# A two-layer trunk with a mixture of experts: step sizes on their own semaphore, u columns first, last expert pair in pieces

### Which function is being tuned?

```python
for l in range(2):                                  # x is 256 x 1024
    h = rms_norm(x, norm1_g[l])
    u, q, k, v, g_ssm, g_attn = split(h @ w_in[l])  # 512, 512, 512, 512, 1024, 1024 columns
    y_ssm = s5_branch(u, a_re, a_im, log_dt, ...)   # dt = exp(log_dt): the step sizes
    y_attn = attention(q, k, v) @ w_attn[l]
    x = x + (sigmoid(g_ssm) * y_ssm + sigmoid(g_attn) * y_attn) @ w_out[l]
    h2 = rms_norm(x, norm2_g[l])
    # each token: best of 4 groups, then best 2 of its 8 experts (32 experts in all)
    x = x + sum over the token's experts e of
            weight * (silu(h2 @ gate[e]) * (h2 @ up[e])) @ w_down[e]
```

### Which lines change?

It does three things. The step sizes of `log_dt` signal `dt_in` instead of `rows_in`; only VectorE's `setup_first` waits for it. In layer 0 the first 512 columns of `w_in` (u) for both halves of the contraction are loaded ahead of the next 512 (q), with semaphores of their own. In the last unit of each layer the h=1 weights come in pieces of 2, 1 and 1 chunks and the down weights in two pieces of 2 chunks, each piece with its own semaphore; the down matmuls run in the order of the pieces; and the next layer's vectors are transposed before h=1, into another bank.

```diff
-    rows_in, setup_in = signal("rows_in", 6 * 16), signal("setup_in", 6 * 16)
+    rows_in, setup_in, dt_in = signal("rows_in", 5 * 16), signal("setup_in", 6 * 16), signal("dt_in", 16)
+    first_u = [signal(f"first_u{i}", 16) for i in range(2)]
+    tail_in = [signal(f"tail_in{n}", 2 * 16) for n in range(5)]
...
+                for i in range(2):
+                    sp.dma_start(wide_slot(i)[:, :, 0:512], flat(win_d[one_layer, :, 4 * i:4 * i + 4, 0:512])).then_inc(first_u[i], 16)
+                for i in range(2):
+                    sp.dma_start(wide_slot(i)[:, :, 512:D], flat(win_d[one_layer, :, 4 * i:4 * i + 4, 512:D])).then_inc(landed[i], 16)
...
+            for e in range(2):
+                load_expert(e, duo_first + e)
+            sp.wait_ge(unit_used, at(unit_used, l, 3 * (UNITS - 2) + 2))
+            for n, (a, b) in enumerate(((0, 2), (2, 3), (3, 4))):
                 for e in range(2):
-                    load_expert(TRIO * part + e, l * EXPERTS + TRIO * (UNITS - 1) + e)
+                    load_piece(n, TRIO + e, duo_first + e, a, b)
+            sp.wait_ge(unit_used, at(unit_used, l, 3 * (UNITS - 2) + 3))
+            for n, (a, b) in enumerate(((0, 2), (2, 4))):
+                for e in range(2):
+                    load_piece(3 + n, 2 * TRIO + e, duo_first + e, a, b)
...
                 for k in range(KC):
                     pe.wait_ge(hT_ready, at(hT_ready, l, k + 1))
-                    if k % 4 == 0:
+                    if k % 4 == 0 and l:
                         weights(k // 4, 0)
+                    elif k % 4 == 0:
+                        pe.wait_ge(first_u[k // 4], 16)
...
+                    if h and last and l < DEPTH - 1:
+                        setup_vectors(l + 1)
                     for k in range(4 * h, 4 * h + 4):
+                        if last and k in (4, 6, 7):
+                            tail((4, 6, 7).index(k))
...
-                if last and l < DEPTH - 1:
-                    setup_vectors(l + 1)
+                if last:
+                    if l < DEPTH - 1:
+                        pe.wait_ge(vec_ready, at(vec_ready, l + 1, 1))
+                    tail(3)
+                    for c in range(2):
+                        for half in range(2):
+                            down(c, half)
+                    tail(4)
+                    for half in range(2):
+                        for c in range(2, 4):
+                            down(c, half)
...
-            put(log_dt, ssm_log_dt[one].to_broadcast([P, GROUPS]))
+            act.dma_start(log_dt, ssm_log_dt[one].to_broadcast([P, GROUPS])).then_inc(dt_in, 16)
...
+            if l < DEPTH - 1:
+                take_vectors(l + 1)
             weigh(main, U, lane_weight[:, :, U], 4)
             activate(main, U)
             leave_back(main, U)
-            if l < DEPTH - 1:
-                take_vectors(l + 1)
```

More of the change, by code:

```diff
@@ L329, in trunk @@
     layer_in, gain_in = signal("layer_in", 4 * 16), signal("gain_in", 16)
-    rows_in, setup_in = signal("rows_in", 6 * 16), signal("setup_in", 6 * 16)
+    rows_in, setup_in, dt_in = signal("rows_in", 5 * 16), signal("setup_in", 6 * 16), signal("dt_in", 16)
+    first_u = [signal(f"first_u{i}", 16) for i in range(2)]
     front_loads = [3, 3, 3, 2, 0, 0, 0, 0, 0, 1, 1]
-    unit_loads = [UNITS - (i % TRIO == 2) for i in range(RING)] + [0, 0]
+    unit_loads = [UNITS - (i % TRIO == 2 or i >= TRIO) for i in range(RING)] + [0, 0]
     landed = [signal(f"landed{i}", 16 * (front_loads[i] + unit_loads[i])) for i in range(RING + 2)]
+    tail_in = [signal(f"tail_in{n}", 2 * 16) for n in range(5)]
     ov_landed = signal("ov_landed", 16 * 6 * OV_PAIRS)
@@ L447, in _ @@
                 sp.wait_ge(unit_used, at(unit_used, l, -2))
-            load_rows(0, win_d, 0, U0)
-            load_rows(1, win_d, 4, U0)
+            if l:
+                load_rows(0, win_d, 0, U0)
+                load_rows(1, win_d, 4, U0)
+            else:
+                for i in range(2):
+                    sp.dma_start(wide_slot(i)[:, :, 0:512], flat(win_d[one_layer, :, 4 * i:4 * i + 4, 0:512])).then_inc(first_u[i], 16)
+                for i in range(2):
+                    sp.dma_start(wide_slot(i)[:, :, 512:D], flat(win_d[one_layer, :, 4 * i:4 * i + 4, 512:D])).then_inc(landed[i], 16)
             for r, b in enumerate((ssm_b_re, ssm_b_im)):
@@ L522, in _, with load_piece @@
                         load_expert(TRIO * part + e, l * EXPERTS + u * TRIO + e)
-            for part in range(3):
-                sp.wait_ge(unit_used, at(unit_used, l, 3 * (UNITS - 2) + part + 1))
-                sp.sem_inc(settled, 1)
-                for e in range(2):
-                    load_expert(TRIO * part + e, l * EXPERTS + TRIO * (UNITS - 1) + e)
+            def load_piece(n, i, index, a, b):
+                sp.dma_start(wide_slot(i)[:, a:b], expert_part(index, i)[:, a:b]).then_inc(tail_in[n], 16)
+            duo_first = l * EXPERTS + TRIO * (UNITS - 1)
+            sp.wait_ge(unit_used, at(unit_used, l, 3 * (UNITS - 2) + 1))
+            sp.sem_inc(settled, 1)
+            for e in range(2):
+                load_expert(e, duo_first + e)
+            sp.wait_ge(unit_used, at(unit_used, l, 3 * (UNITS - 2) + 2))
+            sp.sem_inc(settled, 1)
+            for n, (a, b) in enumerate(((0, 2), (2, 3), (3, 4))):
+                for e in range(2):
+                    load_piece(n, TRIO + e, duo_first + e, a, b)
+            sp.wait_ge(unit_used, at(unit_used, l, 3 * (UNITS - 2) + 3))
+            sp.sem_inc(settled, 1)
+            for n, (a, b) in enumerate(((0, 2), (2, 4))):
+                for e in range(2):
+                    load_piece(3 + n, 2 * TRIO + e, duo_first + e, a, b)
         for half in range(2):
@@ L553, in setup_vectors @@
             pe.sem_inc(settled, 1)
-            pe.transpose(ps[:, 0 if n else 7, 0:N_VEC], rows[0:N_VEC, :],
+            pe.transpose(ps[:, 3 if n else 7, 0:N_VEC], rows[0:N_VEC, :],
                          const("ident")[0:N_VEC, 0:N_VEC]).then_inc(vec_mm, 1)
@@ L615, in project_qkv @@
                 for k in range(KC):
-                    if which == "k" and k % 4 == 0:
+                    if which in "qk" and k % 4 == 0:
                         weights(slot + k // 4, 0)
@@ L910, in unit, with tail @@
             def unit(i, experts, lane_cols, first=False, last=False):
+                def tail(n):
+                    pe.wait_ge(tail_in[n], at(tail_in[n], l, 2 * 16))
                 for h in range(2):
                     pe.wait_ge(main["xT"], at(main["xT"], l, 2 * i + (h + 1)))
-                    for e in range(experts):
-                        slot = TRIO * h + e
-                        pe.wait_ge(landed[slot], at(landed[slot], l, (i + 1) * 16 + 16 * front_loads[slot]))
+                    if h and last and l < DEPTH - 1:
+                        setup_vectors(l + 1)
+                    if not (h and last):
+                        for e in range(experts):
+                            slot = TRIO * h + e
+                            pe.wait_ge(landed[slot], at(landed[slot], l, (i + 1) * 16 + 16 * front_loads[slot]))
                     for k in range(4 * h, 4 * h + 4):
+                        if last and k in (4, 6, 7):
+                            tail((4, 6, 7).index(k))
                         for half in range(2):
@@ L928, in unit, with down @@
                     pe.wait_ge(main["xT"], at(main["xT"], l, 2 * i + 4))
-                if last and l < DEPTH - 1:
-                    setup_vectors(l + 1)
[L931 to L940, removed]
+                def down(c, half):
+                    for n in range(4):
+                        r = slice(LANE * n, LANE * (n + 1))
+                        mm = pe.matmul(ps[r, 2 + half], ffT[:, c, r], lane_cols(n, 2 * TRIO, c, half),
+                                       start=(c == 0), stop=(c == 3), skip_group_check=True)
+                    if c == 3:
+                        mm.then_inc(unit_used if half else main["y0_mm"], 1)
+                if last:
[9 more added lines that the diff above has]
+                            down(c, half)
+                else:
+                    for e in range(experts):
+                        slot = 2 * TRIO + e
+                        pe.wait_ge(landed[slot], at(landed[slot], l, (i + 1) * 16 + 16 * front_loads[slot]))
+                    for half in range(2):
+                        for c in range(4):
+                            down(c, half)
                 scatter(main, i, first, last)
@@ L1277, in take_vectors @@
             ve.wait_ge(vec_mm, at(vec_mm, n, 1))
-            ve.tensor_copy(vec, ps[:, 0 if n else 7, 0:N_VEC]).then_inc(vec_ready, 1)
+            ve.tensor_copy(vec, ps[:, 3 if n else 7, 0:N_VEC]).then_inc(vec_ready, 1)
             ve.wait_ge(vec_ready, at(vec_ready, n, 1))
         def setup_first(n, S):
-            ve.wait_ge(rows_in, at(rows_in, n, per[rows_in.name]))
+            ve.wait_ge(dt_in, at(dt_in, n, 16))
```

### What did one profiled run look like?

The page is one execution under the profiler, slowest core; times in us unless marked ns, Lnnn a source line. Parts: engine busy times, 40 slices in busy tenths (PEclk is TensorE's granted clock), DMA queues, the critical chain, the costliest instruction groups (busy, mean ns, idle before and its releaser), DMA issues.

```text
span 1445.9 us, 18363 instructions
## 1 busy us (share of the span) xinstructions
PE 1177.0 (81%) x7370; PEld 534.4 (37%) x7371; DVE 437.0 (30%) x873; ACT 159.6 (11%) x313; POOL 188.0 (13%) x250
## 2 busy tenths in 40 slices
PE   6988899778877768777899879997876877768787
PEld 5444544433322223222264445453422322223232
DVE  5789422311110101110087892214101110011111
ACT  1310311200000000000014013112000000000000
POOL 2657400000000000000034772000000000000000
PEclk9999899899898989998999989997999898889889
DMA  8323097099999999999945023863999999999995
GB/s 297 122 117 117 22 385 291 34 429 426 428 428 428 428 428 431 428 429 428 417 143 206 27 117 126 325 247 124 427 427 429 428 429 429 428 428 428 429 429 245
DMA packets 57822, 462.16 MB, mean 320 GB/s; under 512 B 19912, under 2 KB 20016, under 8 KB 32176
## 3 DMA queue, kind: packets, MB, share of 16 engines
q1 hardware_dynamic: 56992, 461.44, 76.8%
q10 hardware_dynamic: 784, 0.09, 0.0%
HBM read 460.47 MB, written 1.05 MB: 319 GB/s over the span
## 4 chain that ended last, share of the span: by engine, by line
DMA 40%; PE 39%; DVE 9%; POOL 6%; issue 2%; ACT 2%; SPq 1%; ACTq 0%; DVEq 0%; POOLq 0%
DMA pool_all<-in_w_gate_up_dram 40%; PE ps L921 15%; POOL pool_all L1906 5%; PE ps L766 4%; PE ps L790 4%; DVE pool_all L1421 3%; PE ps L619 3%; PE ps L938 2%; PE ps L734 2%; PE ps L748 2%; PE ps L882 2%; SPq L441 1%; PE ps L905 1%; PE ps L595 1%; PE ps L707 1%
## 5 line engine op out<-in xcount | busy, mean ns | idle before, releaser
L921 PE MATMUL ps<-pool_all 128*32 128x512 f32 (+1 forms) x2816 | 368.3, 684 | 155.9 <-DMA pool_all<-in_w_gate_up_dram 155.9
L921 PEld LDWEIGHTS ps<-pool_all 128*32 128x32 f32 x2816 | 97.4, 124 | 422.0 <-issue 421.5
L1654 DVE SCALAR_TENSOR_TENSOR pool_all<-pool_all,ps 128x512 f32<-128x512 f32 x22 | 15.1, 687 | 552.2 <-ACT pool_all L1190 552.2
L938 PE MATMUL ps<-pool_all 128*32 128x512 f32 (+1 forms) x1408 | 159.5, 606 | 22.2 <-DMA pool_all<-in_w_down_dram 15.7
L734 PE MATMUL ps<-pool_all,hT 128*128 128x512 f32 x256 | 117.2, 612 | 0.0
L882 PE MATMUL ps<-pool_all,hT 128*128 128x128 f32 x704 | 91.8, 293 | 13.8 <-issue 9.0
L882 PEld LDWEIGHTS ps<-pool_all,hT 128*128 128x128 f32 x704 | 87.7, 206 | 30.6 <-issue 30.4
L938 PEld LDWEIGHTS ps<-pool_all 128*32 128x32 f32 x1408 | 45.4, 112 | 121.6 <-issue 120.8
L1190 ACT ACTIVATE pool_all<-ps 128x512 f32<-128x512 f32 x22 | 13.1, 597 | 692.1 <-PE ps L921 692.1
L1906 POOL TENSOR_TENSOR pool_all<-pool_all 128x512 f32<-128x512 f32 x64 | 79.8, 1279 | 38.8 <-DVE pool_all L1421 38.8
L619 PE MATMUL ps<-pool_all,hT 128*128 128x512 f32 x192 | 82.7, 592 | 0.0
(11 more groups left out here) (252 smaller groups left out, 972.5 us busy)
## 6 DMA issues: line engine op xcount, KB each, us to landing
pool_all<-in_w_gate_up_dram SPq DMA_DIRECT2D x128, 2048.0 KB, 26.2
pool_all<-in_w_down_dram SPq DMA_DIRECT2D x64, 2048.0 KB, 27.5
pool_all<-in_w_in_dram SPq DMA_DIRECT2D x16, 2048.0 KB, 12.2
pool_all<-in_w_glu_dram SPq DMA_DIRECT2D x4, 2048.0 KB, 11.1
pool_all<-in_w_out_dram SPq DMA_DIRECT2D x4, 2048.0 KB, 20.3
pool_all<-in_w_attn_dram SPq DMA_DIRECT2D x2, 2048.0 KB, 7.5
xs<-in_x_dram SPq DMA_DIRECT2D x1, 1024.0 KB, 5.0
out_dram<-xs SPq DMA_DIRECT2D x2, 512.0 KB, 2.8
```

The lines of the kernel that those rows point to most:

```text
L921: mm = pe.matmul(ps[r, half], xT[:, k, r], lane_cols(n, TRIO * h, k % 4, half), start=(k == 0), stop=(k == KC - 1), skip_group_check=True)
L938: mm = pe.matmul(ps[r, 2 + half], ffT[:, c, r], lane_cols(n, 2 * TRIO, c, half), start=(c == 0), stop=(c == 3), skip_group_check=True)
```

### How long did it take before?

| what | value |
|---|---|
| time, median of 3 runs | 1448.22 us |
| the profiled execution: its own time / its span | 1447.74 us / 1445.9 us |
| mean granted TensorE clock | 0.919 |
| busy: TensorE, VectorE, ScalarE, GpSimd | 81%, 30%, 11%, 13% |
| chain that ended last: DMA, TensorE, VectorE, GpSimd | 40%, 39%, 9%, 6% |
| read from HBM | 460.47 MB, 319 GB/s over the span, 426 to 431 GB/s in most slices of the expert units |

### What was predicted before the run?

It took the bound to be the path setting the end: TensorE's start through q, k, v, the expert stream and the last units. 3.4 + 1.8 + 1.4 = 6.6 us gave 1441.6 us, between 1438 and 1446 us.

### What happened to the run time?

New time over old: 0.9952, so close to no change.

The changed kernel takes 1442.07 us (median of 6 runs, 1440.06 to 1444.38) against 1448.43 us of the kernel before beside it: 6.4 us less, a ratio of 0.9952 with a 95% interval of 0.9938 to 0.9967. The profiled execution took 1440.06 us with a span of 1438.2 us, 7.7 us less than the profiled one of before, which is a little more than the medians differ by, as 1440.06 us is also the shortest of the six runs.

What follows compares the result with a forecast made beforehand.

Steps and rivals of the forecast that it cites:

- The start: At kernel start, the first transpose needlessly waits for step sizes; u could begin up to 3.9 us earlier, about 3.4 us counted.
- whole slots would then hold u up: At u's start, waiting for whole 2 MB slots would delay u; loading the u columns ahead, half of that, removes this wait.
- The way to slower that the prediction named: Half rows of `w_in` at half speed: k's columns some 10 us later, TensorE stopped about 6 us, about 1451 us; slower: 0.06.
- The start passes through the expert stream whole: From u through q, k, v into the expert stream, the earlier start reaches the end whole: about 3.4 us.
- The last unit can lose only its idle time: Last unit of each layer: only idle time before h=1 goes, 1.77 us and 1.39 us; the 7.07 us of h=1 stay.
- The split of the down weights gives nothing of its own: Last units: ScalarE's copy releases the down matmuls; the split only keeps 1.4 us from becoming a wait for the last weights.
- The moved transpose of the vectors: In the last units, transposing the vectors before h=1 costs at one place what it saves at the other.

### Why the prediction came out right, and which of its steps were off

The main cause of the measured 6.4 us (1448.43 to 1442.07 us) is in two parts of about the same size: TensorE begins u, the first projection, about 3.4 us earlier and this goes through to the end, and the last expert unit of each layer loses the idle gap in which TensorE waited for its h=1 weights (the second half of gate and up). Made alone, the changed start gave a ratio of 0.9983 (0.9975 to 0.9992) and the changed last units 0.9983 (0.9974 to 0.9992), 2.5 us each; both together gave 0.9952 (0.9938 to 0.9967), and 0.9959 (0.9945 to 0.9973) when the changed kernel was run again on another chip. The sum of the parts lies within these intervals.

**The start: 3.4 us were forecast, and 3.39 us were there.** The prediction said that TensorE's first transpose waits for the step sizes, which it does not read, and that without them u could begin up to 3.9 us earlier. The transpose moved from 11.24 to 7.92 us and u from 14.96 to 11.57 us. The prediction also said that whole slots would then hold u up and that the columns ahead take this wait away. With the step sizes moved alone, u waited 2.33 us for its slot, its 64 matmuls took 15.57 instead of 14.56 us, and the kernel took 1449.86 us against 1449.05 us: nothing gained. So the two edits of the start are worth something only together. The way to slower that the prediction named, half rows of `w_in` at half speed with a stop at the columns of k, did not come: between 11 and 15 us the queues moved 388 GB/s after and 414 GB/s before, u began without a wait, and the matmuls of q, k and v took 41.37 us without a gap in both.

**The start passes through the expert stream whole: right.** With the start alone changed, u began 3.52 us and the last unit of layer 0 began 3.51 us earlier. The queues are full there, but what they start on comes earlier too.

**The last unit can lose only its idle time, 1.77 and 1.39 us: the mechanism was right, the sizes in the profile were not.** The prediction added these two and held the 7.07 us of h=1 and the down matmuls as fixed. The idle time went, and h=1 kept its 7.07 us. From its start to the first down matmul the last unit took 20.15 us before and 18.19 us after in layer 0, 19.43 and 18.13 us in layer 1, so 1.96 and 1.30 us less, close to what was priced. What was put at nothing is the clock of the 64 down matmuls. In layer 0 they went from 8.54 us, the first 2 us at a granted clock of 0.50 (1.2 GHz), to 7.07 us at 1.00 (2.4 GHz), so the last unit as a whole lost 3.43 us where 1.77 us were priced. In layer 1 they went from 7.07 to 8.05 us, and of 1.39 us only 0.31 us are left. The two misses point in opposite directions; that they come to 3.74 us together, near the 3.16 us priced, is luck.

That the gap ahead of h=1 brings the half clock behind it is not shown. Of the sixteen last units in the eight profiled executions, seven of the eight with such a gap had the clock at 0.50 around the start of the down matmuls, and five of the eight without it had too. All sixteen have a wait of 2.56 to 2.58 us for VectorE shortly ahead. With the gap gone but the down weights loaded whole, the clock of layer 0 fell within this wait, although TensorE had done just what it does in the changed kernel, where it did not fall.

The Trainium skill says on its page "TensorE: Matmul & The Clock Gate", in Part 1, that the gate passes either half or all of the pulses and that the number of matmuls that run slow at the start of a kernel differs between runs of one kernel. The traces agree on the two levels: windows of 0.50 hold 12 or 13 matmuls in 2 us where those of 1.00 hold up to 24. They show such a difference far behind the start too: the same stretch of layer 1 took 8.05 and 7.88 us in two executions of the changed kernel, and 7.07 us in one kernel and 9.34 us in another with the same code there.

**The split of the down weights gives nothing of its own and only keeps the time won from turning into a wait for the last weights: both halves held.** With the h=1 weights whole and the down weights in pieces, TensorE waited 1.57 and 1.78 us ahead of h=1, and the first down matmul came 19.81 and 19.82 us after the start of the unit, against 19.43 to 20.16 us in the kernels without any pieces. With the h=1 weights in pieces and the down weights whole, TensorE waited 0.55 us in layer 0 and 1.21 us in layer 1 for the down weights, and the first down matmul came after 18.95 and 18.60 us instead of 18.19 and 18.13 us. So the down pieces keep 0.76 and 0.47 us. In that kernel the down matmuls also took 9.15 and 9.79 us instead of 7.07 and 8.05 us, at the lower clock; in layer 0 the clock had fallen before the wait for weights, so this part is not shown to be a price of whole down weights. The kernel took 1446.02 us, a ratio of 0.9975 (0.9966 to 0.9984) to before; its interval just meets those of the changed kernel.

**The moved transpose of the vectors costs at one place what it saves at the other: near enough.** In layer 0 it stands for 0.19 us between h=0 and h=1 and shortens the way from the turned activations to the down matmuls by 0.34 us, from 716.27 - 715.47 = 0.80 us to 709.93 - 709.47 = 0.46 us.

What stays open: the runs of one kernel spread over more than a single part is worth, 1441.63 to 1445.16 us for the change repeated and 1442.74 to 1448.2 us for the last units alone, and the one execution profiled of each of these two lies in the lower half of its range. So the 28.89 and 29.82 us of the last units may be the better case of the changed kernel. The longer executions go with a lower mean granted clock: of the change repeated, the two runs below 1442 us have 0.918 and 0.915 and the three at 1445 us 0.908 to 0.910; of the last units alone, the five up to 1445.47 us have 0.915 to 0.917 and the seven from 1446.69 us on 0.909 to 0.914. Where in these executions the time is lost was not seen. By times alone, whole and split h=1 weights (1445.47 and 1445.0 us on one chip) are not told apart; that the pieces take the wait away is shown by the traces.

### What carries over to other kernels?

Two waits in a row on one engine have to be removed together: taking the first one away alone moved the idle time to the next wait. At the start that left nothing of the gain, and in the last unit 0.55 and 1.21 us of the time won came back as a wait for the down weights. A wait that never ends last in the profile of before may be the next in line once the one ahead of it is shorter, so ask for each weight when it lands against when its reader would come after the change.

When a few microseconds are compared between two profiled executions, read the granted clock of the matmuls behind each wait. Here the same 64 down matmuls took 7.07 to 9.79 us, which is as much as the gap that was removed, and in either direction. A stretch that ends ahead of them, and a second execution of the same kernel, tell what the edit did from what the clock did.

### What did the runs show of the hardware?

The granted clock fell to 0.50 around the start of the last units' down matmuls in twelve of sixteen cases, with no single wait of TensorE there longer than 2.58 us. In one of them it fell within such a wait, straight behind two runs of 64 matmuls of 7.07 us each with no gap between them. The price was 0.8 to 2.7 us on 64 matmuls that take 7.07 us at the full clock.

TensorE's rate at the start does not follow the column of the granted clock: u's 64 matmuls took 13.98 us and 14.66 us in two executions of the changed kernel, 14.56 us in the kernel before and 15.57 us behind a wait of 2.33 us, with the column at 1.00 throughout. And a load of the step sizes spread to 128 partitions, 16 KB issued at 3.02 us, took until 11.15 us to land behind the other small loads of its queue and beside the weights, while in the changed kernel the 8 KB of rows issued just ahead of it, at 2.48 us, were there at 7.84 us; the load of the step sizes took 6.9 us there.
